# Two-block weight pieces, relu and square on one engine, and quarter banks for two chunks

### What is the reference?

```python
x = x + y @ w_out
xn = rmsnorm(x, norm_mlp_g)
hid = square(relu(xn @ w_ff1))        # w_ff1: 1024 x 4096
x = x + hid @ w_ff2                   # w_ff2: 4096 x 1024
return rmsnorm(x, norm_final_g)
```

### Which lines change?

From `ff2`'s first chunk on, `ff2` goes in pieces of two blocks, and `ff1` from chunk 2 on too; the lags are set anew for them. ScalarE squares the hidden chunk from `relu` in SBUF, where VectorE multiplied it with the bank. Half 1 of `ff2`'s chunk 6, like that of chunk 7, is added up in the two quarter banks; the transposes of chunk 7 stand between its quarters. In the last chunk the two-block piece is done for both quarters first, then each quarter's two single blocks. VectorE's addition of the bank of half 1 comes a few pieces earlier.

```diff
--- before.py
+++ after.py
@@ -42,13 +42,13 @@
         out += [Piece(kind, 0, 0, 0, 4), Piece(kind, 0, 0, 4, 4)]
 
     out += [Piece("out", 0, n, k0, 4) for k0 in (4, 0) for n in range(NH)]
-    for c in range(CHUNKS + 1):
-        if c < CHUNKS:
-            out += [Piece("ff1", c, 0, k0, 4) for k0 in (0, 4)]
-        if 1 <= c < CHUNKS:
-            out += [Piece("ff2", c - 1, n, 0, 4) for n in range(NH)]
-    out += [Piece("ff2", CHUNKS - 1, 0, 0, 4), Piece("ff2", CHUNKS - 1, 1, 0, 2), Piece("ff2", CHUNKS - 1, 1, 2, 1),
-            Piece("ff2", CHUNKS - 1, 1, 3, 1)]
+    for c in range(CHUNKS):
+        size = 2 if c >= 2 else 4
+        out += [Piece("ff1", c, 0, k0, size) for k0 in range(0, KB, size)]
+        if c:
+            out += [Piece("ff2", c - 1, n, k0, 2) for n in range(NH) for k0 in range(0, JB, 2)]
+    out += [Piece("ff2", CHUNKS - 1, n, k0, 2) for n in range(NH) for k0 in (0, 2)][:-1]
+    out += [Piece("ff2", CHUNKS - 1, 1, 2, 1), Piece("ff2", CHUNKS - 1, 1, 3, 1)]
     return out
 
 
@@ -70,11 +70,10 @@
 
 LAST_PIECES = range(FF2_END[CHUNKS - 1][0] + 1, len(PIECES))
 
-RELU_LAG = [2] + [3] * (CHUNKS - 3) + [2, 2]
-SQUARE_LAG = [1] + [2] * (CHUNKS - 1)
-TRANSPOSE_LAG = [1] + [2] * (CHUNKS - 2)
-HIDDEN_HI_LAG = [4] + [5] * (CHUNKS - 2) + [3]
-HIDDEN_LO_LAG = [3] + [5] * (CHUNKS - 2) + [3]
+RELU_LAG = [2] + [4] * (CHUNKS - 2) + [3]
+TRANSPOSE_LAG = [1] + [4] * (CHUNKS - 2)
+HIDDEN_HI_LAG = [5] + [9] * (CHUNKS - 3) + [8, 4]
+HIDDEN_LO_LAG = [4] + [9] * (CHUNKS - 3) + [8, 4]
 
 
 
@@ -449,9 +448,9 @@
                 for c in range(CHUNKS):
                     if n == FF1_END[c] + RELU_LAG[c]:
                         act.wait_ge(piece_done, FF1_END[c] + 1)
-                        if c >= 2:
-                            act.wait_ge(hid_ready, c - 1)
                         nc.scalar.activation(relu[c % 2], psum[BANK_FF1[c % 2]][:, :], ACT.Relu).then_inc(relu_ready, 1)
+                        act.wait_ge(relu_ready, c + 1)
+                        nc.scalar.activation(hid[:, c % 2, :], relu[c % 2], ACT.Square).then_inc(hid_ready, 1)
                     if n == FF1_END[c] + HIDDEN_HI_LAG[c]:
                         act.wait_ge(hid_transposed, c + 1)
                         if c >= 2:
@@ -542,6 +541,11 @@
 
             for n in range(V_END + 1, len(PIECES)):
                 split_lo(n)
+                if n == FF1_END[CHUNKS - 2] + 6:
+                    dve.wait_ge(inv_mean_ready, 2)
+                    dve.wait_ge(piece_done, FF2_END[CHUNKS - 3][1] + 1)
+                    nc.vector.scalar_tensor_tensor(x[:, wide(1)], psum[BANK_FF2[1]][:, :], inv_mean[:, 2:3],
+                                                   x[:, wide(1)], ALU.mult, ALU.add).then_inc(all_but_last_added, 1)
                 if n == V_END + 1:
                     for half in range(NH):
                         dve.wait_ge(rows_transposed, half + 1)
@@ -614,20 +618,10 @@
                     dve.wait_ge(mean_step, 2)
                     nc.vector.reciprocal(inv_mean[:, 2:3], meansq[:, 2:3]).then_inc(inv_mean_ready, 1)
                 for c in range(CHUNKS):
-                    if n == FF1_END[c] + SQUARE_LAG[c]:
-                        dve.wait_ge(relu_ready, c + 1)
-                        nc.vector.tensor_tensor(hid[:, c % 2, :], psum[BANK_FF1[c % 2]][:, :], relu[c % 2],
-                                                ALU.mult).then_inc(hid_ready, 1)
                     if n == FF1_END[c] + HIDDEN_LO_LAG[c]:
                         dve.wait_ge(hid_hi_ready, c + 1)
                         nc.vector.tensor_tensor(hid_lo[:, c % 2, :, :], by_block(psum[BANK_HID[c % 2]][:, :]),
                                                 hid_hi[:, c % 2, :, :].bitcast(F32), ALU.subtract).then_inc(hid_lo_ready, 1)
-                if n == FF2_END[CHUNKS - 1][0]:
-
-                    dve.wait_ge(inv_mean_ready, 2)
-                    dve.wait_ge(piece_done, FF2_END[CHUNKS - 2][1] + 1)
-                    nc.vector.scalar_tensor_tensor(x[:, wide(1)], psum[BANK_FF2[1]][:, :], inv_mean[:, 2:3],
-                                                   x[:, wide(1)], ALU.mult, ALU.add).then_inc(all_but_last_added, 1)
 
 
             dve.wait_ge(piece_done, FF2_END[CHUNKS - 1][0] + 1)
@@ -691,7 +685,7 @@
                     return p.k0 == JB, p.k0 == 0
                 if p.kind == "ff2":
 
-                    return p.c == 0 and p.k0 == 0, p.c == CHUNKS - 1 - p.n and p.k0 + p.nk == JB
+                    return p.c == 0 and p.k0 == 0, p.c == CHUNKS - 1 - 2 * p.n and p.k0 + p.nk == JB
                 return p.k0 == 0, p.k0 + p.nk == KB
 
             def wait_lo(n):
@@ -722,7 +716,7 @@
                 p = PIECES[n]
                 first, last = first_last(p)
 
-                fresh = n == 0 or p.kind == "out" or p.kind == "ff1" and p.c == 0 or p.kind == "ff2" and p.n == 0
+                fresh = n == 0 or p.kind == "out" or p.kind == "ff1" and p.c == 0 or p.kind == "ff2" and p.n == 0 and p.c < CHUNKS - 1
                 passes = ["hi hi", "hi lo", "lo hi"] if fresh else ["hi hi", "lo hi", "hi lo"]
                 pe.wait_ge(w_hi_ready, n + 1)
                 for i in range(3 * p.nk):
@@ -740,21 +734,28 @@
                                             stop=last and i == 3 * p.nk - 1)
                 return done
 
+            def quarter_of(n, q):
+
+                p = PIECES[n]
+                pe.wait_ge(w_hi_ready, n + 1)
+                for i in range(3 * p.nk):
+                    kk, step = i % p.nk, i // p.nk
+                    if step == 2 and kk == 0:
+                        wait_lo(n)
+                    at = split_block(n, kk, q * QUARTER, QUARTER)
+                    done = nc.tensor.matmul(psum[BANK_LAST[q]][:, 0:QUARTER], block_of(p, kk)[step == 1],
+                                            (w_lo if step == 2 else w_hi)[:, at],
+                                            start=p.c == CHUNKS - 2 and p.k0 == 0 and i == 0,
+                                            stop=p.c == CHUNKS - 1 and p.k0 + p.nk == JB and i == 3 * p.nk - 1)
+                return done
+
             def last_products():
 
                 for q in range(len(QUARTERS)):
-                    for n in LAST_PIECES:
-                        p = PIECES[n]
-                        pe.wait_ge(w_hi_ready, n + 1)
-                        for i in range(3 * p.nk):
-                            kk, step = i % p.nk, i // p.nk
-                            if step == 2 and kk == 0:
-                                wait_lo(n)
-                            at = split_block(n, kk, q * QUARTER, QUARTER)
-                            done = nc.tensor.matmul(psum[BANK_LAST[q]][:, 0:QUARTER], block_of(p, kk)[step == 1],
-                                                    (w_lo if step == 2 else w_hi)[:, at], start=p.k0 == 0 and i == 0,
-                                                    stop=p.k0 + p.nk == JB and i == 3 * p.nk - 1)
-                    done.then_inc(quarter_done, 1)
+                    quarter_of(LAST_PIECES[0], q)
+                for q in range(len(QUARTERS)):
+                    quarter_of(LAST_PIECES[1], q)
+                    quarter_of(LAST_PIECES[2], q).then_inc(quarter_done, 1)
 
             def halo_products(n):
 
@@ -856,8 +857,12 @@
                     products(n, lambda: transpose_stream(0), 6).then_inc(piece_done, 1)
                 elif n == OUT_END[1] + 1:
                     products(n, lambda: transpose_stream(1), 6).then_inc(piece_done, 1)
-                elif n == FF1_END[CHUNKS - 1] + 2:
-                    products(n, lambda: transpose_hidden(CHUNKS - 1), 8).then_inc(piece_done, 1)
+                elif p.kind == "ff2" and p.c == CHUNKS - 2 and p.n == 1:
+
+                    quarter_of(n, 0)
+                    if p.k0 == 0:
+                        transpose_hidden(CHUNKS - 1)
+                    quarter_of(n, 1).then_inc(piece_done, 1)
                 elif n >= LAST_PIECES.start:
                     if n == LAST_PIECES.start:
                         last_products()
```

### Where does the old version spend its time?

The page is one execution under the profiler, slowest core; times in us unless marked ns, Lnnn a source line. Parts: engine busy times, 40 slices in busy tenths (PEclk is TensorE's granted clock), DMA queues, the critical chain, the costliest instruction groups (busy, mean ns, idle before and its releaser), DMA issues.

```text
span 161.8 us, 2374 instructions; the slowest of 8 cores (160.0 to 161.8 us)
## 1 busy us (share of the span) xinstructions
PE 150.1 (93%) x700; PEld 121.5 (75%) x700; DVE 131.2 (81%) x132; ACT 111.2 (69%) x117; POOL 10.3 (6%) x25
## 2 busy tenths in 40 slices
PE   6996999999999999999999999999999989979930
PEld 6854888778888887888888888868888768757830
DVE  0675756868998889999999867899997798698952
ACT  3375739599998758699665683887676677667231
POOL 4470005000000000000000000000000000000030
PEclk9999999999999999999999999999999999999997
DMA  4999999999999999999999999999999999970003
GB/s 121 261 292 328 339 327 343 346 340 320 344 357 342 334 354 338 348 332 320 342 271 312 330 336 334 359 338 334 352 332 346 352 338 338 330 258 23 0 0 130
DMA packets 8187, 47.92 MB, mean 296 GB/s; under 512 B 944, under 2 KB 1200, under 8 KB 3184
## 3 DMA queue, kind: packets, MB, share of 16 engines
q1 hardware_dynamic: 8032, 47.52, 87.9%
q10 hardware_dynamic: 144, 0.26, 0.4%
HBM read 47.25 MB, written 0.52 MB: 295 GB/s over the span
## 4 chain that ended last, share of the span: by engine, by line
DMA 41%; PE 37%; DVE 10%; ACT 5%; issue 3%; SPq 1%; DVEq 1%; ACTq 0%
DMA raw<-weights 41%; PE bank L739 25%; DVE w_lo L484 7%; ACT w_hi L367 4%; PE bank L764 3%; PE bank L767 3%; PE bank L754 2%; PE bank L773 1%; DVE xt_lo L497 1%; PE bank L801 1%; PE bank L798 1%; PE bank L809 1%; PE bank L845 1%; SPq L288 1%; ACT xt_hi L376 1%
## 5 line engine op out<-in xcount | busy, mean ns | idle before, releaser
L484 DVE TENSOR_TENSOR w_lo<-raw,w_hi 128x2048 fp32r<-128x2048 f32 (+2 forms) x51 | 101.2, 1996 | 15.1 <-ACT w_hi L367 14.2
L367 ACT ACTIVATE w_hi<-raw 128x2048 fp32r<-128x2048 f32 (+2 forms) x51 | 85.1, 1681 | 27.5 <-DMA raw<-weights 25.5
L739 PE MATMUL bank<-w_hi,xt_hi 128*128 128x512 f32 x96 | 27.9, 404 | 1.7 <-ACT w_hi L367 1.7
L739 PE MATMUL bank<-w_lo,xt_hi 128*128 128x512 f32 x96 | 27.3, 396 | 0.4 <-DVE w_lo L484 0.2
L739 PE MATMUL bank<-w_hi,xt_lo 128*128 128x512 f32 x96 | 26.6, 391 | 0.0
L739 PE MATMUL bank<-w_lo,left_hi 128*128 128x512 f32 x76 | 21.0, 396 | 1.7 <-DVE w_lo L484 1.7
L739 PEld LDWEIGHTS bank<-w_lo,xt_hi 128*128 128x128 f32 x96 | 17.6, 188 | 5.7 <-issue 2.4
L739 PEld LDWEIGHTS bank<-w_hi,xt_hi 128*128 128x128 f32 x96 | 17.1, 188 | 5.4 <-issue 2.5
L739 PEld LDWEIGHTS bank<-w_hi,xt_lo 128*128 128x128 f32 x96 | 18.0, 188 | 4.0
L739 PE MATMUL bank<-w_hi,left_hi 128*128 128x512 f32 x76 | 20.6, 392 | 0.0
L739 PE MATMUL bank<-w_hi,left_lo 128*128 128x512 f32 x76 | 20.5, 391 | 0.0
(11 more groups left out here) (100 smaller groups left out, 101.0 us busy)
## 6 DMA issues: line engine op xcount, KB each, us to landing
raw<-weights SPq DMA_DIRECT2D x39, 1024.0 KB, 19.7
raw<-weights SPq DMA_DIRECT2D x8, 512.0 KB, 12.5
raw<-weights SPq DMA_DIRECT2D x3, 256.0 KB, 18.3
raw<-head SPq DMA_DIRECT2D x1, 480.0 KB, 3.7
raw<-x_t_rest SPq DMA_DIRECT2D x1, 384.0 KB, 7.5
pool_map_head_sb<-pool_map_head SPq DMA_DIRECT2D x1, 288.0 KB, 17.2
out<-mixer SPq DMA_DIRECT2D x2, 128.0 KB, 2.3
out<-mixer ACTq DMA_DIRECT2D x1, 256.0 KB, 2.4
```

What stands on the lines that cost most here:

```text
L367: nc.scalar.activation(w_hi[:, in_split(n)], raw[:, in_raw(n)], ACT.Copy).then_inc(w_hi_ready, 1)
L484: nc.vector.tensor_tensor(w_lo[:, in_split(n)], raw[:, in_raw(n)], w_hi[:, in_split(n)].bitcast(F32), ALU.subtract).then_inc(w_lo_ready, 1)
L739: done = nc.tensor.matmul(target(p), stationary, moving, start=first and i == 0, stop=last and i == 3 * p.nk - 1)
```

### What were the times without the change?

| | |
|---|---|
| time, median of 3 runs (lowest to highest) | 163.45 us (162.9 to 163.53) |
| the profiled execution: its time / its span | 163.59 us / 161.8 us |
| spans of the 8 cores | 160.0 to 161.8 us |
| TensorE matmul (PE), weight load (PEld) busy | 150.1 us (93%), 121.5 us (75%) |
| VectorE (DVE), ScalarE (ACT) busy | 131.2 us (81%), 111.2 us (69%) |
| DMA | 47.92 MB, mean 296 GB/s |
| 39 loads of 1024 KB, issue to landing | 19.7 us median |
| 8 loads of 512 KB, issue to landing | 12.5 us median |
| chain that ended last: DMA, PE, DVE, ACT | 41%, 37%, 10%, 5% |

### Did it help?

Faster: a run takes 0.72% less time than it did.

| | before | after |
|---|---|---|
| time, median of 10 runs each | 163.31 us | 162.16 us |
| ratio after / before, 95% interval | | 0.9928 (0.9911 to 0.9944) |
| the profiled execution: its time / its span | 163.59 / 161.8 us | 162.2 / 160.4 us |
| spans of the 8 cores | 160.0 to 161.8 us | 158.1 to 160.4 us |
| VectorE, ScalarE busy | 131.2, 111.2 us | 127.5, 119.0 us |

The change makes the kernel 1.15 us faster, 0.7%. Some executions run in a slow state with a lower granted clock (one of the ten after, at 180.29 us), and all ratios here compare the others alone. The row of stops is worked out from the trace: matmuls of 512 columns start 228 ns apart when nothing holds TensorE up, and a stop is what a distance of over 330 ns has beyond 229 ns. It was read on all eight cores of each profiled execution.

The account below looks back on a forecast made before the run. The prediction took the weight stream to bound the steady stretch, with gains only at the end, between 1.9 and 3.8 us. Taking 2.8 us, 163.45 less 2.8 gave 160.7 us, range 159.0 to 163.3 us.

Parts of the forecast that it names:

- The weight stream sets the pace: Steady stretch: a chunk's transfers need about 12.3 us, TensorE's work about 11.6 us, so the stretch keeps its length.
- The same data is ready about 1.9 us earlier: Near the end: two-block splits of 1.06 and 1.24 us replace 1.93 and 2.30 us, so data is ready 1.9 us earlier.
- After that TensorE meets the later pieces, not its own backlog: End of the kernel: last split done near 150.6 us, last quarter near 151.5 us; another 0.9 us (up to 1.9).
- Smaller transfers: Last 74 us of the stream: 320 GB/s for about 338 loses 4.2 us, time near 164.8 us; slower, chance 0.11.
- Load of ScalarE and VectorE: Each chunk: ScalarE goes from 8.8 to about 10.2 us, VectorE stays near 10.6 us; both fit in 12.3 us.

### Why was the prediction right in direction and wrong in size?

The forecast was 160.7 us, a gain of 2.8 us; the gain is 1.15 us, from 163.31 to 162.16 us. Two steps failed: the stream does not set the pace of the middle stretch, where half of the gain came, and the part of the gain put on the very end was not there.

**What made the kernel faster.** From about 14 us on TensorE is at work nearly without a break, and what can be won is the time it stands still. Summed over its stops after 58 us that was 2.1 us a core before and is 0.8 us after, 1.3 us less, against 1.15 us measured. Most stops are waits for VectorE's `w_lo`, the rest of a weight piece after rounding; some 0.2 us of the 2.1 were waits of the hidden layer's transposes for VectorE's square, and of those none is left. The finer pieces shorten the way from landing to `w_lo`: with two-block pieces alone the kernel took 162.61 us against 163.16, and with everything but them 163.24 us. Of the other parts the square's move keeps new stops away: with the square back on VectorE the time was 162.74 us and the stops 1.7 us, as VectorE stood up to 1.15 us for relu ahead of a split that TensorE needed. The Trainium skill, page "TensorE: Matmul & The Clock Gate", section "Architectural detail: the array is 16× 32×32, not 1× 128×128", says that the queues of ScalarE and VectorE are strictly first in, first out; the trace of that kernel agrees: the split's `w_hi` was ready at 143.36 us, and the split, behind the square in VectorE's program, began at 144.55 us.

**"The weight stream sets the pace", so that the steady stretch keeps its length: wrong, the step that failed in the mechanism.** The prediction set 12.3 us of transfers for each chunk of the hidden layer against 11.6 us of TensorE work and took the longer. But the stream came into this stretch with a lead, and TensorE used it up: after the change its chunks follow each other every 11.37 us up to 111 us with no wait, and before it, on five of the eight cores, the first stop past 70 us comes at 122 us or later. Where the prediction read bubbles between 120 and 130 us on core 3, no stop falls, only two waits of under 0.1 us; the next stop is at 130.1 us. And the stretch did not keep its length: its stops between 70 and 136 us shrank from 0.80 to 0.14 us a core, half of the gain, though the stream had become no faster. With 6.3 MB taken off the stream of the kernel before, 18 us of transfers at 340 GB/s, the time fell by only 2.6 us, to 160.58 (2.0 to 3.8 us by the interval). So the forecast of 2.8 us asked for about all that a much shorter stream gave. The other way the stream is not free: with the splits of before and loads of half the size, the kernel took 2% longer.

**"The same data is ready about 1.9 us earlier" near 142 us: right in the data, less in the work.** With two-block pieces the two splits measured 1.05 and 1.22 us, and on core 3 TensorE took up the first products with the chunk's `w_lo` 2.08 us earlier. But by then it had done two of the high by high products where it had done four before, so two more of 0.23 us lay ahead: 1.62 us net.

**"After that TensorE meets the later pieces, not its own backlog", for another 0.9 us (up to 1.9): wrong; this is the mis-sized term.** On core 3 it measured -0.08 us. From taking up those products to the last one, core 3 needed 11.57 us before (143.68 to 155.25) and 12.11 us after (141.60 to 153.71), of which 0.46 us are the two products. The last split was done at 152.1 us and not at 150.6, and even so TensorE did not wait for it: from 147.94 us on it did 36 products back to back. It was its own backlog that it met, and there was hardly any idle time to win: the last 24 products got shorter (3.30 to 2.88 us, their waits for single blocks gone), and chunk 6 in quarter banks (24 short products cost 0.15 us more than 12 wide ones, 2.88 against 2.73) and small new stops at the splits from 144 to 149 us took that back. So core 3 gained 1.62 less 0.08, 1.54 us; the mean core's last product came 1.3 us earlier.

**Smaller transfers: named as the way to the other side, and half true.** Here the stream did get slower: from 100 to 140 us all cores moved 328 to 331 GB/s where they had moved 343 to 345, from 60 to 140 us it is 2% less (329 to 331 where it was 334 to 339), and the last bytes landed 1.4 us later (147.9 against 146.5 us by the packets in the trace, means of eight cores). But it was not the 320 GB/s of the prediction, and with the finer splits the time fell all the same. The rate from 100 to 140 us was as low in every kernel with two-block pieces, and not in the one with all else but them. With the four-block pieces kept and each brought by two half-size loads, the kernel was 2% slower (0.7 to 3.3%); with 16 instead of 12 small pieces in flight the ratio to before was 0.9955, no better than the 0.9928 with 12. Both speak for the size of the transfers and against the amount in flight, and neither settles it: from 60 to 100 us small loads moved as much as large ones (329 to 332 against 326 to 334 GB/s). The Trainium skill, page "DMA: Bandwidth & Descriptors", section "Measured (HBM→SBUF, 128 partitions, SWDGE, issued from GpSimd)", advises transfers of 1 MiB or more; the traces here agree in part, with 2% less at 512 KB from 60 to 140 us, all of it after 100 us.

**Load of ScalarE and VectorE.** That both would fit was right: between 100 and 140 us on core 3 they were 32.2 and 34.6 us busy of 40, and the stops of TensorE there shrank.

**What stays open.** Why small loads are slower only after 100 us, and how much of the 1.4 us later stream is paid in stops, is not shown. What the quarter banks and the new order of the last products add was not measured by themselves, and whether another place for VectorE's square would do as well as ScalarE was not tried.

### What carries over to other kernels?

A DMA share of 1.00 does not show that the stream sets the time: add up the gaps between the starts of the matmuls on every core first. That sum, here 2.1 us, came near to the 2.3 us by which the last product moved when 13% of the bytes were left out. It does not bound what slower data costs. When a wait is cut, look which split TensorE needs next and how many products it has before it; here the finer pieces gave about half of the gain alone, and the other half came only with the square out of VectorE's way, as otherwise a stop came up at another split. Finer transfers shorten the way from landing to use but can slow the stream, so cut the pieces only where the data is waited for.

### What did the runs show of the hardware?

With all cores streaming and the DMA engines shown as busy throughout, kernels with loads of 512 KB moved 328 to 332 GB/s a core from 100 to 140 us where those with 1024 KB moved 343 to 346. This held on all eight cores in each of six kernels profiled with all their bytes, two with large loads and four with small ones. From 60 to 100 us the same kernels moved 327 to 333 and 326 to 334 GB/s, so the size of the loads alone does not fix the rate. With the small loads, 16 in flight in place of 12 (18.7 us from issue to landing in place of 14.8) did not raise it, on another chip. ScalarE's square of 128x512 from SBUF to SBUF took 634 ns, against 590 ns for relu from PSUM and 686 ns for VectorE's product before.
